# Low parts of the stationary tiles: from Pool to VectorE, in tile order

## The edit

Pool's loop over the 24 tiles goes, and only its fills of the bias rows stay. VectorE does the same 48 subtractions: the first two ahead of the normalised rows, the two of tile n + 1 behind the work that it does during tile n, and in the output projection at fixed places between the low parts of w_out, the residuals, the ada steps and the second norm. `lhs_half(b)` gives the source of half b, `wsplit[0]` its high part, `wsplit[1]` its low part.

```diff
--- before.py
+++ after.py
@@ -384,15 +384,10 @@
                 pool.dma_start(acc[0:1, j % 2, :], b_ada[:, j * D:(j + 1) * D]).then_inc(brow_in[j], 16)
 
             bias_row(2)
-            for n in range(NP + NM):
-                for b in (2 * n, 2 * n + 1):
-                    pool.wait_ge(lhs_high, b + 1)
-                    nc.gpsimd.tensor_tensor(wsplit[1][:, b % 2], lhs_half(b), as_f32(wsplit[0][:, b % 2]),
-                                            ALU.subtract).then_inc(lhs_low, 1)
-                if n == 0:
-                    bias_row(3)
-                if n - 1 in REDUCE_AFTER and REDUCE_AFTER[n - 1] < 4:
-                    bias_row(REDUCE_AFTER[n - 1] + 2)
+            bias_row(3)
+            for j in sorted(REDUCE_AFTER.values()):
+                if j < 4:
+                    bias_row(j + 2)
 
             for t in range(NT):
                 pool.wait_ge(h2_ok, 2 * t + 2)
@@ -726,6 +721,14 @@
             V.scalar_tensor_tensor(out=mod1[:, 1, :], in0=bank[7][:, KD:2 * KD], scalar=1.0, in1=prmT[:, KD:2 * KD],
                                    op0=ALU.add, op1=ALU.mult).then_inc(mod1_ok, 1)
             dve.wait_ge(mod1_ok, 2)
+
+            def lhs_part(b):
+                dve.wait_ge(lhs_high, b + 1)
+                V.tensor_tensor(wsplit[1][:, b % 2], lhs_half(b), as_f32(wsplit[0][:, b % 2]),
+                                ALU.subtract).then_inc(lhs_low, 1)
+
+            for b in range(2):
+                lhs_part(b)
 
             def norm_low(k):
                 dve.wait_ge(rhs_high, k + 1)
@@ -788,6 +791,9 @@
                     for j, k in todo[:min(ADA_PER, len(todo) - (48 - 16 - BEFORE_MIX))]:
                         ada(j, k)
                     todo = todo[min(ADA_PER, len(todo) - (48 - 16 - BEFORE_MIX)):]
+                if n + 1 < len(tiles):
+                    for b in (2 * n + 2, 2 * n + 3):
+                        lhs_part(b)
             after(len(tiles) - 1)
 
             def split_low(e, chunks, slots, waits=None):
@@ -840,18 +846,31 @@
 
             dve.wait_ge(bc_ev, 4)
             dve.wait_ge(scale_ok, 2)
+
+            def out_part(h, t):
+                for b in range(2 * (NP + h * NT + t), 2 * (NP + h * NT + t) + 2):
+                    lhs_part(b)
+
+            out_part(0, 0)
             split_out_low(0)
+            out_part(0, 1)
             for t, n in ((0, 2), (1, 2), (2, 1)):
+                if t + 2 < NT:
+                    out_part(0, t + 2)
                 residual(0, t)
                 ada_next(n)
+            out_part(1, 0)
             split_out_low(1)
             residual(0, NT - 1)
+            out_part(1, 1)
             residual(1, 0)
             ada_next(1)
+            out_part(1, 2)
             residual(1, 1)
             norm2_mean(0, 2)
             norm2_root(1, 0, 2)
             norm2_rows(0, 0)
+            out_part(1, 3)
             norm2_rows(0, 1)
             residual(1, 2)
             norm2_rows(1, 0)
```

## What the kernel has to compute

```python
mod = silu(c) @ w_ada + b_ada                  # six rows of 1024: sh1, sc1, g1, sh2, sc2, g2
h = rmsnorm(x, norm1_g) * (1 + sc1) + sh1
proj = h @ w_in                                # (512, 1024) @ (1024, 2048), columns B | C | h | v
y_conv = B * causal_conv3(C * h, conv_w)       # 512 channels
y_pool = multiscale_pool(v) @ pool_w * pool_scale   # 512 channels, windows 2, 4, 8, 16
x = x + g1 * (concat(y_conv, y_pool) @ w_out)  # (512, 1024) @ (1024, 1024)
h2 = rmsnorm(x, norm2_g) * (1 + sc2) + sh2
x = x + g2 * moe(h2)                           # 16 experts, the best 2 of one group for each token
out = rmsnorm(x, final_g)
```

## Baseline

| what | value |
|---|---|
| median of 3 runs | 587.85 us (587.0 to 588.67) |
| the profiled execution, its span | 585.9 us |
| PE busy | 489.2 us (83%) |
| VectorE (DVE) busy | 410.2 us (70%) |
| ScalarE (ACT) busy | 252.6 us (43%) |
| Pool busy | 128.5 us (22%) |
| one input tile of 24 matmuls in the chain that ended last | 5.49 us |
| Pool, line 390, halves of the input weights | 32 of 1547 ns |
| Pool, line 390, halves of the mixed rows | 16 of 1440 ns |

### Profiler output for the unedited kernel

How to read it: one execution, slowest core, us unless ns; L and a number is a source line. 1 busy time by engine, 2 the same in 40 slices (tenths; PEclk the granted TensorE clock), 3 DMA queues, 4 the chain that set the end, 5 groups by cost and what they waited for, 6 DMA issues and landing times.

```text
span 585.9 us, 6140 instructions
## 1 busy us (share of the span) xinstructions
PE 489.2 (83%) x2123; PEld 354.5 (61%) x2123; DVE 410.2 (70%) x497; ACT 252.6 (43%) x341; POOL 128.5 (22%) x125
## 2 busy tenths in 40 slices
PE   0447999999899861689999999999999999999800
PEld 0345777777677641576766676667766776667300
DVE  0777579997797988577675657665776567665446
ACT  3534333232444460265464545555564546463102
POOL 3022445665444233100001000101010101000150
PEclk9957999999999995689999999999999999999965
DMA  8999523756937250658899999999999999945184
GB/s 274 411 391 393 206 106 144 287 190 242 400 142 271 118 214 2 252 184 318 311 355 365 397 371 367 397 401 378 373 380 410 379 371 367 375 163 180 51 316 171
DMA packets 47507, 167.36 MB, mean 286 GB/s; under 512 B 3552, under 2 KB 4096, under 8 KB 47488
## 3 DMA queue, kind: packets, MB, share of 16 engines
q1 hardware_dynamic: 39104, 143.15, 65.1%
q0 software_dynamic: 6384, 22.57, 10.0%
q10 hardware_dynamic: 2000, 1.38, 0.8%
HBM read 154.52 MB, written 12.58 MB: 285 GB/s over the span
## 4 chain that ended last, share of the span: by engine, by line
PE 73%; DVE 14%; DMA 3%; issue 3%; ACT 3%; POOL 2%; SPq 0%; POOLq 0%; DVEq 0%; ACTq 0%
PE bank L1280 31%; PE bank L1287 19%; PE bank L1192 11%; PE bank L1234 5%; DVE acc L709 4%; PE bank L1268 3%; DVE work L872 2%; DMA x_sb<-in_x_dram 2%; POOL low L390 2%; DVE low L803 1%; PE bank L1294 1%; PE bank L1217 1%; DMA ring<-y_rows,slot_main 1%; PE bank L1179 1%; DVE ring L1129 1%
## 5 line engine op out<-in xcount | busy, mean ns | idle before, releaser
L797 DVE TENSOR_TENSOR low<-ring,high 128x1024 fp32r<-128x1024 f32 x124 | 147.6, 1222 | 34.2 <-ACT high L575 26.4
L575 ACT ACTIVATE high<-ring 128x1024 fp32r<-128x1024 f32 x128 | 130.4, 1059 | 31.2 <-PE bank L1280 31.2
L1287 PE MATMUL bank<-ring,work 128*128 128x512 f32 x256 | 112.6, 593 | 1.0 <-DVE acc L1010 1.0
L1280 PE MATMUL bank<-high 128*128 128x512 f32 x256 | 81.7, 401 | 3.8 <-DVE low L797 2.2
L1287 PEld LDWEIGHTS bank<-ring,work 128*128 128x128 f32 x256 | 47.5, 190 | 54.9 <-issue 53.6
L1280 PE MATMUL bank<-low,high 128*128 128x512 f32 x256 | 80.6, 396 | 0.0
L1280 PE MATMUL bank<-high,low 128*128 128x512 f32 x256 | 80.4, 396 | 0.0
L709 DVE SCALAR_TENSOR_TENSOR acc<-ring,c_act,acc 128x1024 f32<-128x1024 f32 x48 | 73.9, 1540 | 4.0
L390 POOL TENSOR_TENSOR low<-ring,high 128x512 fp32r<-128x512 f32 x32 | 49.5, 1547 | 49.5 <-ACT high L498 49.5
L1192 PE MATMUL bank<-high 128*128 128x512 f32 x128 | 54.5, 426 | 4.3 <-DVE low L732 2.8
L1280 PEld LDWEIGHTS bank<-high 128*128 128x128 f32 x256 | 47.8, 192 | 13.5 <-issue 4.3
(11 more groups left out here) (166 smaller groups left out, 588.3 us busy)
## 6 DMA issues: line engine op xcount, KB each, us to landing
ring<-in_w_gate_up_dram SPq DMA_DIRECT2D x32, 2048.0 KB, 14.0
ring<-in_w_down_dram SPq DMA_DIRECT2D x16, 2048.0 KB, 10.6
ring<-in_w_ada_dram SPq DMA_DIRECT2D x8, 2048.0 KB, 10.8
ring<-in_w_ada_dram SPq DMA_DIRECT2D x8, 1024.0 KB, 18.1
ring<-in_w_in_dram SPq DMA_DIRECT2D x8, 1024.0 KB, 15.1
y_rows<-acc POOLq DMA_DIRECT2D x15, 512.0 KB, 8.5
ring<-in_w_out_dram SPq DMA_DIRECT2D x2, 2048.0 KB, 7.7
x_sb<-in_x_dram SPq DMA_DIRECT2D x4, 512.0 KB, 9.6
```

The source lines that it names most:

```text
L575: nc.scalar.activation(wchunk[0][:, k % 4], ring_k[slots[k // 4]][:, k % 4, :], ACT.Copy).then_inc(gu_high, 1)
L797: V.tensor_tensor(wchunk[1][:, k % 4], ring_k[slots[k // 4]][:, k % 4, :], as_f32(wchunk[0][:, k % 4]), ALU.subtract).then_inc(gu_low, 1)
L1280: last = mm(bank[h][:], xselT[a][:, k, :], wchunk[w][:, k % 4, h * F:(h + 1) * F], start=k == 0 and q == 0, stop=k == KD - 1 and q == 2)
L1287: last = mm(bank[2 + h][:], hidT[:, k, :], ring_k[slot][:, k, h * HALF:(h + 1) * HALF], start=k == 0, stop=k == KF - 1)
```

## Expected

The prediction took TensorE to set the pace through both projections, with VectorE's late halves making it stand. It summed 587.9 us before, +7 us input projection and +4 us output projection to 599 us, range 592 to 606.

## Measured

New time over old: 1.023, so slower.

The kernel now takes 601.21 us (598.98 to 603.17, 4 runs) against 587.66 us (4 runs) before: a ratio of 1.023, with a 95% interval of 1.020 to 1.0261. It is slower, by 13.5 us between the medians. The profiled execution took 598.98 us, with a span of 596.9 us against 585.9 us. It was the fastest of the four, at a mean granted clock of 0.932; the other three took 599.89, 602.54 and 603.17 us at 0.929, 0.927 and 0.926. So what is read from this profile lies at the low end of the loss.

A forecast was written before the change was run, and what follows sets the result against it.

The forecast's parts named there:

- TensorE bound both projections, with next to nothing to win: Both projections: TensorE sets the pace; 1.4 us lost to Pool, about 1 us at the last pooling tile, nearly all recoverable.
- Relief of VectorE from Pool: Input projection: ada steps fall from 1695 ns to 1.4 us beside an idle Pool; 24 give back about 7 us.
- Input projection, forecast +7 us: Input projection: +8 us from late halves, less 2 us given back, plus 1 us for two halves ahead of normalised rows.
- Output projection and second norm, forecast +4 us: Output projection: 4 us more waiting before the second column half, 2 us for halves before second norm, 2 us taken back.
- The strongest way to the other side: VectorE's relief from Pool covers the added 31 us, only Pool's late halves vanish, ending at 585 us; chance of faster 0.06.

## Looking back

### Why the prediction was right, and which term was off

The forecast was 599 us, with a range of 592 to 606; measured were 601.21 us. The direction and the mechanism held.

**The main cause.** VectorE runs its instructions in the order of the program. The change gives every stationary half (128x512 of a tile's stationary operand) a turn in that queue, and only two halves are buffered. Where the convolution behind an h tile and three ada steps (each adds 128 rows of w_ada, scaled, into a row accumulator) came between two halves, 6.8 to 7.3 us of other work, TensorE, whose tile lasts 5.5 us, stood 3.5, 0.9 and 2.2 us. That it is the order and not the amount of work is shown by the kernel that keeps all 48 subtractions on VectorE, with Pool as idle as in the change, and, once the normalised rows are done, puts at most 3.7 us of other work between two halves of one projection: 586.88 us, against 601.21 us for the change and 587.54 us for the kernel before.

**TensorE bound both projections, with next to nothing to win.** Right. It had lost 1.4 us to Pool's subtractions in the input projection, and the waits for Pool did vanish.

**Relief of VectorE from Pool.** Forecast: 7 us from 24 ada steps. Measured 1695 to 1282 ns, 9.9 us. The forecast took 1.4 us for a step beside an idle Pool, from 16 steps in 22.96 us; but that time holds the gaps between them and a last step of 2.10 us beside a subtraction on Pool, while 1695 ns is one step without its gap. The relief was not enough in the changed order, because work that ends sooner in a quiet tile does not help the crowded one. It is large, though: with Pool kept busy on scratch data, the well ordered kernel went from 586.88 to 599.21 us. The Trainium skill, page "SBUF — State Buffer", section "SBUF: two separate sides", says that a GpSimd operation that reads SBUF and a VectorE operation with two SBUF inputs take one shared port pair in turn, each for a whole instruction. By that rule an ada step, with both tensors in SBUF, stretches while Pool subtracts, and the product that reads one tensor from a bank (where matmuls leave their results) does not. The traces agree: 1655 against 1280 ns for an ada step with Pool busy or quiet, 678 against 684 ns for the product. An ada step that began at 76.81 us, inside a subtraction on Pool that ended at 77.79 us, took 2.06 us; a product that ran within another, from 98.10 to 99.14 us, took 0.68 us.

**Input projection, forecast +7 us.** Measured +7.2 us, in part by luck. The forecast was 8 us for late halves, less 2 us given back, plus 1 us for the two halves ahead of the first normalised rows. The stands for halves came to 7.2 us: 3.5, 0.9 and 2.2 us at three h tiles, forecast at 1 to 3 us each, and one of 0.7 us. Behind the longest, 1.8 us went into slow matmuls, which the forecast left out. Against this, 1.2 us of waits for Pool's halves were gone. The first normalised row did start 1.2 us later behind its modulation row, but TensorE ended its second tile only 0.3 us later, and began the first h tile 0.7 us earlier (36.92 against 37.57 us behind the modulation row): its wait of 0.5 us for the last pooled rows was gone. That is 7.2 + 1.8 - 1.2 - 0.7 = 7.1 us. Spreading the 24 ada steps over more tiles, and nothing else, brought this stage from 113.1 to 106.5 us.

**Output projection and second norm, forecast +4 us.** Measured +5.3 us; this is the term that was too small. The forecast was about 4 us more waiting ahead of the second half of the columns, 2 us for halves between the residuals and the second norm, and 2 us taken back. TensorE waited 9.0 us for low parts here, 6.3 us for those of w_out and 2.7 us for stationary halves, against 3.3 us before for both: 3.4 us more at the second half of the columns (a stand of 3.45 us and a wait of 0.6 us, against 0.7 us), 1.6 us more at the second norm (2.1 against 0.5 us), and 0.8 us more ahead of the first half of the columns (2.9 against 2.1 us), which the forecast did not have. Left out was what follows a stand: the granted clock fell to half speed, 1.2 of 2.4 GHz, and the 48 matmuls behind the stand of 3.45 us took 12.58 us where 48 take 11.0 us. With that, these come to 7.3 us, so about 2 us were given back elsewhere, as forecast; where, was not traced. Two stands of 3.5 us thus cost 3.4 us in slow matmuls, of the 12.6 us that both stages lost.

All these stage figures are from the fastest of four executions. With the halves of the output projection alone on VectorE the kernel took 595.91 us in the median, 8.4 us more than before, and with those of the input projection alone 592.63 us, 5.1 us more. By the medians, then, the output projection's term was too small by half, and the input projection's too large.

**The strongest way to the other side** (the relief covers the extra work, 585 us) did not happen in this order. It is what the reordered kernel reaches, 586.88 us, and it fails again at once when Pool is busy.

### What to carry to other kernels

When work moves to an engine with an in-order queue that feeds the busiest engine through two buffers, look at the other work that stands between two feeds, and not at the engine's busy share: here up to 7.3 us between feeds cost 13.5 us in all, and the same work in pieces of at most 3.7 us cost nothing. The length of a piece is not all. The same 6.8 us cost TensorE 3.5 us at one tile and 0.9 us at another, where it had 1.9 us of other matmuls (the spread of a bias row) to run meanwhile. Judge a split of vector work between VectorE and Pool with the stretched durations, since here an idle Pool gave VectorE 9.9 us on its ada steps alone. And price a stand of TensorE with the slow matmuls that may follow it: two stands of 3.5 us came to 5.2 and 5.0 us.

### What was unexpected of the hardware

Whether the clock falls behind a stand could not be told from the length of the stand alone. In the profiled execution of the full change TensorE stood 2.86 us at the start of the output projection and went on at a granted clock of 1.00. In that of the kernel with only the output projection's halves on VectorE it stood 2.86 us at the same place, and the clock was 0.50 for some 6 us, so that 72 matmuls took 19.48 instead of 16.62 us. Later in the same stage both stood about 2.1 us ahead of 12 matmuls, which took 3.01 us in the first and 4.57 us in the second. By stages of the profiled executions the parts are thus larger than the whole: 7.0 and 10.0 us apart against 7.2 and 5.3 us together. The medians of all runs do add up, 5.1 and 8.4 us alone and 13.5 us together.

This looks like a difference between executions more than between kernels. The four executions of the full change took 598.98, 599.89, 602.54 and 603.17 us at mean granted clocks of 0.932, 0.929, 0.927 and 0.926, and the profile without the half clock behind the 2.86 us is that of the fastest. The kernel with another order in the input projection alone took 590.69 us once at 0.934, and 595.64 to 596.61 us three times at 0.930 to 0.926. That the slower ones lost the clock behind the same stand is not shown, as only one execution of each kernel has a trace. What decides between the two cases stays open; no run varied the moment of the stand. The Trainium skill, page "TensorE: Matmul & The Clock Gate", section "What's actually happening", says that the clock has two levels, 1.2 and 2.4 GHz, and is set by how busy the engine has been recently. The traces agree on the two levels (0.50 and 1.00 are all that stretches away from a switch show).
